# First loads in order of need, split scan and parameter buffers, eight early gates and an output projection begun by column block in a bidirectional encoder layer

## What was changed

- The loads of the tables (`lam`, `expo`, `vecs`, `kpos`) are issued behind the fourth norm, and those of `wus` behind the second x tile and the second norm, where all were issued at the start.
- The products that rotate the scanned states back go to the upper half of `Qt` and no longer to `Xt`.
- The parameters of `prep1` have two buffers (`PB`) by turns.
- The halo columns of the convolution branch are copied by one instruction for two columns.
- Eight S gates (those of odd m) are computed in stream D where it was six; their stores and those of `yc_d` carry a scheduling lag of 2 us where it was 4, and the gates use four staging tiles where they used two.
- In stream M the weight buffers are split: five for `w_s_up`, two for gates. The loads of `w_o` are released by other products.
- The output projection first computes all four column blocks for tiles 0 to 2, block by block, with three buffers of results, and then goes on tile by tile.

```diff
--- before.py
+++ after.py
...
 LO = 16512
 HI = 229376
 NPOS = (130, 258)
-EARLY = (1, 3, 5, 7, 9, 11)
+LATE = (0, 2, 4, 6, 8, 10, 12, 14)
+EARLY = (1, 3, 5, 7, 9, 11, 13, 15)
 
 TABLE_SET = {AF.Sqrt: "sqrt", AF.Exp: "exp", AF.Gelu_apprx_tanh: "gelu", AF.Sin: "silu", AF.Tanh: "silu", AF.Silu: "silu"}
 
...
         if i == 0:
             S.dma("sp", cb[:], cb_d, 114688, "cb", writes=["cb"])
             S.dma("sp", gpre[:], gains_d[0], 1048576, "gpre", writes=["gpre"])
-            S.dma("sp", lam[:], lam_d, 98304, "lam", writes=["lam_s"])
-            S.dma("sp", expo[:], cf_d[:, 0:1152], 589824, "expo", writes=["expo"])
-            S.dma("sp", vecs[:], vecs_d, 69632, "vecs", writes=["vecs"])
-            S.dma("sp", kpos[:], cf_d[:, 1152:1412], 133120, "kpos", writes=["kpos"])
-    for m in range(8):
-        S.dma("pool", flat(wus[:, m, :, :]), w_in[m], 1048576, "wus%d" % m, writes=[("wus", m)])
-
     def norm(i):
         kind, t = tiles[i]
         P = 32 if kind == "edge" else 128
...
             uproj(hTf[:, :, :], [("hTf", t, h) for t in range(4) for h in range(2)], (i - 12) // 4, 1)
 
     norm(0)
-    for i in range(5):
+    stage_a(0)
+    for m in range(8):
+        S.dma("pool", flat(wus[:, m, :, :]), w_in[m], 1048576, "wus%d" % m, reads=[("xin1", 0)] if m == 0 else [("small", 1)], writes=[("wus", m)])
+    for i in range(1, 5):
         stage_a(i)
 
 
     S.stream = "S"
+    for (dst, src, n, name) in ((lam, lam_d, 98304, "lam_s"), (expo, cf_d[:, 0:1152], 589824, "expo"), (vecs, vecs_d, 69632, "vecs"),
+                                (kpos, cf_d[:, 1152:1412], 133120, "kpos")):
+        S.dma("sp", dst[:], src, n, name, reads=[("small", 3)], writes=[name])
     tbK = S.tile("tbK", [128, 2, 18 * 64], F32, 146496)
     wtab = S.tile("wtab", [128, 2, 8 * 64], F32, 155712)
     sm = S.tile("sm", [128, 16, 64], F32, 208320)
...
     Vst = [S.tile("Vst%d" % i, [128, 2, 2, 4, 128], BF16, 189056 + 4096 * i) for i in range(2)]
     tA = S.tile("trA", [128, 1032], F32, 197248)
     tB = S.tile("trB", [128, 1032], I32, 201376)
-    pB = S.tile("pB", [128, 4, 128], F32, 205504)
+    PB = [S.tile("pB0", [128, 4, 128], F32, 205504), S.tile("pB1", [128, 4, 128], F32, 144192)]
 
     def prep1(b):
         p = b % 2
-        S.dma("sp", flat(pB[:]), pB_d[b], 262144, "pB", writes=["pB"])
+        pB, pk = PB[p], "pB%d" % p
+        S.dma("sp", flat(pB[:]), pB_d[b], 262144, pk, writes=[pk])
         cc = lambda i: mk(pB[:, i, :], [[16, 8], [0, 8], [1, 16]])
         aa = lambda v: mk(v, [[1, 8], [64, 8], [0, 16]], off=8 * b)
         v4 = lambda v: v.rearrange("p (a b c) -> p a b c", a=8, b=8)
...
         m1 = lambda i: flat(M1[p][:, i, :, :])
         ww = lambda i: flat(Wt[:, i, :, :])
         BR, BI, CR, CI = range(4)
...
         zs = mk(Pt[:], [[W, 2], [NP, 4], [1, 128]], off=k0 - 1)
         cs = mk(CO[d][:], [[0, 2], [NP, 4], [1, 128]], off=k0)
         ss = mk(SN[d][:], [[-W, 2], [NP, 4], [1, 128]], off=W + k0)
-        o3 = lambda t: t[:, 0:1024].rearrange("p (r a k) -> p r a k", r=2, a=4)
-        S.tt(o3(Xt), zs, cs, ALU.mult, 1024, PK + ["CO%d" % d], XK)
-        S.tt(o3(Qt), zs, ss, ALU.mult, 1024, PK + SK, ["Qt"])
-        S.tt(Gt[:, d, :, :, :].rearrange("p r a k -> p r (a k)"), Xt[:, 0:1024].rearrange("p (r k) -> p r k", r=2), swap(Qt, 512), ALU.add, 1024,
-             XK + ["Qt"], [("Gt", d)])
+        o3 = lambda o: Qt[:, o:o + 1024].rearrange("p (r a k) -> p r a k", r=2, a=4)
+        S.tt(o3(1024), zs, cs, ALU.mult, 1024, PK + ["CO%d" % d], ["Qt", "Qt_hi"])
+        S.tt(o3(0), zs, ss, ALU.mult, 1024, PK + SK, ["Qt"])
+        S.tt(Gt[:, d, :, :, :].rearrange("p r a k -> p r (a k)"), Qt[:, 1024:2048].rearrange("p (r k) -> p r k", r=2), swap(Qt, 512), ALU.add, 1024,
+             ["Qt", "Qt_hi"], [("Gt", d)])
 
     def out_stage(b):
         p = b % 2
...
             S.mms([(pg[:], wg[:, k, :], hT[:, k, cs], k == 0, k == 15, 512) for k in range(16)], [wgk] + HT, [pgk])
             S.act(TC[blk][:], pg[:], AF.Tanh, 512, [pgk, "hb"], ["tc%d" % blk], bias=hb[:, 16 + m:17 + m], scale=0.5)
             S.stt(YS[blk][:], TC[blk][:], 1.0, pc[:], ALU.add, ALU.mult, 512, ["tc%d" % blk, pck], ["ys%d" % blk])
-            S.dma("sp", yc_d[m][:, cs], YS[blk][:], 262144, "ys%d" % blk, reads=["ys%d" % blk], writes=[("yc_d", m, blk)], lag=4.0)
-    for m in EARLY:
+            S.dma("sp", yc_d[m][:, cs], YS[blk][:], 262144, "ys%d" % blk, reads=["ys%d" % blk], writes=[("yc_d", m, blk)], lag=2.0)
+    KEEP = list(zip(YS + TC, ("ys0", "ys1", "tc0", "tc1")))
+    for e, m in enumerate(EARLY):
         wg, wgk = wload(w_in[32 + m])
         for blk in range(2):
             cs = slice(512 * blk, 512 * blk + 512)
             pg, pgk = bank("d")
             S.mms([(pg[:], wg[:, k, :], hT[:, k, cs], k == 0, k == 15, 512) for k in range(16)], [wgk] + HT, [pgk])
-            S.act(YS[blk][:], pg[:], AF.Tanh, 512, [pgk, "hb"], ["ys%d" % blk], bias=hb[:, m:m + 1], scale=0.5)
-            S.dma("sp", gs_d[m][:, cs], YS[blk][:], 262144, "ys%d" % blk, reads=["ys%d" % blk], writes=[("gs_d", m, blk)], lag=4.0)
+            kt, kk = KEEP[(2 * e + blk) % 4]
+            S.act(kt[:], pg[:], AF.Tanh, 512, [pgk, "hb"], [kk], bias=hb[:, m:m + 1], scale=0.5)
+            S.dma("sp", gs_d[m][:, cs], kt[:], 262144, kk, reads=[kk], writes=[("gs_d", m, blk)], lag=2.0)
 
 
     S.stream = "M"
...
     GK = [("gT", b, g8) for b in range(8) for g8 in range(8)]
     g3 = S.tile("g3", [128, 8, NTOK], BF16, 179264)
     YR = [S.tile("yr%d" % i, [128, NTOK], F32, 195648 + 4096 * i) for i in range(4)]
-    WM = [S.tile("wm%d" % i, [128, 24, 128], BF16, 35904 + 6144 * i) for i in range(3)]
+    WS = [S.tile("ws%d" % i, [128, 8, 128], BF16, 35904 + 2048 * i) for i in range(5)]
+    WG = [S.tile("wg%d" % i, [128, 16, 128], BF16, 46144 + 4096 * i) for i in range(2)]
     TS = [S.tile("tsm%d" % i, [128, 512], F32, 54336 + 2048 * i) for i in range(4)]
     mgd = S.tile("mgd", [128, 16, NTOK], BF16, 64576)
     GS = [S.tile("gs%d" % i, [128, NTOK], F32, 162880 + 4096 * i) for i in range(2)]
...
 
 
     for m in range(16):
-        wi = m % 3
-        wb, wk = WM[wi], "wm%d" % wi
-        S.dma("pool", flat(wb[:, 0:8, :]), w_s_up[m], 524288, wk + "s", writes=[(wk, 0)])
+        wi, gi = m % 5, LATE.index(m) % 2 if m in LATE else 0
+        S.dma("pool", flat(WS[wi][:]), w_s_up[m], 524288, "ws%d" % wi, writes=["ws%d" % wi])
         yr, yk = YR[m % 4], ("yr%d" % (m % 4),)
         if m in EARLY:
-            gi = EARLY.index(m) % 2
-            gs, gk = GS[gi], ("gs%d" % gi,)
-            S.dma("sp", gs[:], gs_d[m], 524288, "gs%d" % gi, reads=[("gs_d", m, 0), ("gs_d", m, 1)], writes=[gk])
+            ei = EARLY.index(m) % 2
+            gs, gk = GS[ei], ("gs%d" % ei,)
+            S.dma("sp", gs[:], gs_d[m], 524288, "gs%d" % ei, reads=[("gs_d", m, 0), ("gs_d", m, 1)], writes=[gk])
         else:
-            S.dma("pool", flat(wb[:, 8:24, :]), w_in[32 + m], 1048576, wk + "g", writes=[(wk, 1)])
+            S.dma("pool", flat(WG[gi][:]), w_in[32 + m], 1048576, "wg%d" % gi, writes=["wg%d" % gi])
         S.dma("sp", yr[:], yc_d[m], 524288, "yr%d" % (m % 4), reads=[("yc_d", m, 0), ("yc_d", m, 1)], writes=[yk])
         for blk in range(2):
             cs = slice(512 * blk, 512 * blk + 512)
...
                 src, sk_ = gs[:, cs], gk
             else:
                 pg, pgk = bank("all")
-                S.mms([(pg[:], wb[:, 8 + k, :], hT[:, k, cs], k == 0, k == 15, 512) for k in range(16)], [(wk, 1)] + HT, [pgk])
+                S.mms([(pg[:], WG[gi][:, k, :], hT[:, k, cs], k == 0, k == 15, 512) for k in range(16)], ["wg%d" % gi] + HT, [pgk])
                 S.act(t[:], pg[:], AF.Tanh, 512, [pgk, "hb"], [tk], bias=hb[:, m:m + 1], scale=0.5)
                 src, sk_ = t[:], tk
             pc, pck = bank("all")
-            S.mms([(pc[:], wb[:, k, :], g3[:, k, cs], k == 0, k == 7, 512) for k in range(8)], [(wk, 0)] + G3, [pck])
+            S.mms([(pc[:], WS[wi][:, k, :], g3[:, k, cs], k == 0, k == 7, 512) for k in range(8)], ["ws%d" % wi] + G3, [pck])
             S.stt(t[:], src, 1.0, pc[:], ALU.add, ALU.mult, 512, [sk_, pck], [tk])
             S.stt(mgd[:, m, cs], t[:], 0.5, yr[:, cs], ALU.mult, ALU.add, 512, [tk, yk], [("mgd", m, blk)])
 
...
     for nb in range(4):
         for kq in range(4):
             S.dma("pool", flat(wo[:, nb, 4 * kq:4 * kq + 4, :]), w_o[nb][:, 2048 * kq:2048 * kq + 2048], 1048576, "wo%d" % nb,
-                  reads=[("mgd", max(0, 4 * nb + kq - 2), 0)], writes=[("wo", nb, kq)])
+                  reads=[("g3", 4 * nb + kq, 0) if nb < 2 else ("mgd", (6 if nb == 2 else 11) + kq, 0)], writes=[("wo", nb, kq)])
     gpost = S.tile("gpost", [128, D], F32, 162880)
     gfpre = S.tile("gfpre", [128, D], F32, 171072)
     S.dma("sp", gpost[:], gains_d[1], 1048576, "gpost", writes=["gpost"])
     S.dma("sp", gfpre[:], gains_d[2], 1048576, "gfpre", writes=["gfpre"])
```

(62 more changed lines are left out.)

## What the kernel has to compute

```python
h = rms_norm(h_stream, g_mix_pre)                       # (4, 2064, 2048)
u_s, x_c, b_c, c_c, gl_s, gl_c = split(h @ w_in)        # 1024 x4, 2048 x2 columns
# branch S: state-space model, complex diagonal, both directions, 64 groups
y_s = s5_bidirectional(u_s, lam, log_dt, b, c, d_skip)
y_s = gelu(y_s)
y_s = y_s * sigmoid(y_s @ w_glu + b_glu)
y_s = y_s @ w_s_up
# branch C: gated centred convolution of three taps
y_c = (b_c * centred_dwconv3(c_c * x_c, conv_w, conv_b)) @ w_c_up
# merge and output projection
merged = sigmoid(gl_s + gb_s) * y_s + sigmoid(gl_c + gb_c) * y_c
h_stream = h_stream + rms_norm(merged @ w_o, g_mix_post)
# feed-forward
gate, up = split(rms_norm(h_stream, g_ffn_pre) @ w_ffn_in)
h_stream = h_stream + rms_norm((silu(gate) * up) @ w_ffn_out, g_ffn_post)
```

## The kernel as it stood

| | us |
|---|---|
| median of 3 runs | 1941.4 (1941.2 to 1949.49) |
| profiled execution, its own time | 1945.09 |
| its span, slowest core (core 4) | 1944.0 |
| spans of the 8 cores | 1935.6 to 1944.0 |
| TensorE matmul busy | 1756.8 (90%) |
| VectorE busy | 705.7 (36%) |
| ScalarE busy | 495.3 (25%) |

### Its profile

The page is one execution under the profiler, slowest core; times in us unless marked ns, Lnnn a source line. Parts: engine busy times, 40 slices in busy tenths (PEclk is TensorE's granted clock), DMA queues, the critical chain, the costliest instruction groups (busy, mean ns, idle before and its releaser), DMA issues.

```text
span 1944.0 us, 24726 instructions; the slowest of 8 cores (1935.6 to 1944.0 us)
## 1 busy us (share of the span) xinstructions
PE 1756.8 (90%) x9451; PEld 838.3 (43%) x9616; DVE 705.7 (36%) x827; ACT 495.3 (25%) x946; POOL 116.0 (6%) x222
## 2 busy tenths in 40 slices
PE   0699999999899528899999999999999999999998
PEld 0354555544344213334444444444444444444443
DVE  2964369877677562223552000000000100001024
ACT  3553454554444422001432000000000000001010
POOL 0000000000000000111000000000000000000000
PEclk9999999999999859999999999999999999999999
DMA  9461464565566641998445353646555440434356
GB/s 224 151 184 34 83 91 73 83 112 107 113 124 122 134 109 56 204 207 179 153 151 113 67 87 65 117 73 109 96 85 99 83 72 27 89 67 82 78 142 220
DMA packets 84276, 216.94 MB, mean 112 GB/s; under 512 B 33952, under 2 KB 34464, under 8 KB 77344
## 3 DMA queue, kind: packets, MB, share of 16 engines
q0 software_dynamic: 31392, 121.65, 38.0%
q1 hardware_dynamic: 49600, 88.78, 14.8%
q10 hardware_dynamic: 3168, 4.92, 0.7%
HBM read 302.27 MB, written 34.67 MB: 173 GB/s over the span
## 4 chain that ended last, share of the span: by engine, by line
PE 79%; DMA 8%; DVE 6%; issue 4%; ACT 2%; SPq 1%; POOL 0%; DVEq 0%; ACTq 0%; POOLq 0%
PE ps L217 78%; DMA xin<-xseq 2%; DMA wm<-w_s_up 2%; DMA wr<-w_in 1%; SPq L211 1%; DMA gs_d<-ys 1%; PE ps L223 1%; DVE Pt L253 1%; DMA pB<-pB 1%; DVE Qt L239 1%; DVE Xt L239 1%; DVE ptmp L239 1%; DVE Wt L239 0%; DVE xs L242 0%; ACT Xt L233 0%
## 5 line engine op out<-in xcount | busy, mean ns | idle before, releaser
L217 PE MATMUL ps<-hN,wf 128*128 128x512 bf16 x2759 | 605.1, 379 | 3.0
L217 PEld LDWEIGHTS ps<-hN,wf 128*128 128x128 bf16 x2816 | 275.4, 98 | 331.8
L217 PE MATMUL ps<-hT,wr 128*128 128x512 bf16 (+1 forms) x1695 | 328.6, 350 | 20.7 <-DMA wr<-w_in 9.8
L217 PE MATMUL ps<-wfo,agr 128*128 128x512 bf16 x1380 | 302.6, 379 | 1.5
L239 DVE TENSOR_TENSOR agr<-ps,sgt 128x512 bf16<-128x512 f32 x88 | 60.8, 691 | 535.8 <-PE ps L217 535.8
L217 PEld LDWEIGHTS ps<-hT,wr 128*128 128x128 bf16 x1728 | 164.9, 98 | 170.9 <-issue 29.4
L217 PEld LDWEIGHTS ps<-wfo,agr 128*128 128x128 bf16 x1408 | 137.8, 98 | 166.1
L233 ACT ACTIVATE sgt<-ps 128x512 f32<-128x512 f32 x88 | 52.5, 597 | 535.1 <-PE ps L217 535.0
L217 PE MATMUL ps<-wo,mgd 128*128 128x512 bf16 x501 | 110.6, 379 | 0.8 <-DVE mgd L242 0.2
L239 DVE TENSOR_TENSOR facc<-ps,gp2a 128x512 f32<-128x512 f32 x24 | 16.6, 692 | 212.2 <-ACT sqj L233 151.6
L233 ACT ACTIVATE sqj<-ps 128x512 bf16<-128x512 f32 x32 | 19.1, 596 | 269.3 <-PE ps L217 267.6
(11 more groups left out here) (132 smaller groups left out, 1391.8 us busy)
## 6 DMA issues: line engine op xcount, KB each, us to landing
wf<-w_ffn_in POOLq DMA_DIRECT2D x88, 512.0 KB, 5.2
wr<-w_in POOLq DMA_DIRECT2D x46, 512.0 KB, 6.3
wfo<-w_ffn_out POOLq DMA_DIRECT2D x16, 1408.0 KB, 10.8
xin<-xseq SPq DMA_DIRECT2D x16, 1024.0 KB, 6.2
yc_d<-ys SPq DMA_DIRECT2D x32, 256.0 KB, 3.1
yr<-yc_d SPq DMA_DIRECT2D x16, 512.0 KB, 10.3
wo<-w_o POOLq DMA_DIRECT2D x16, 512.0 KB, 15.5
xr<-xseq SPq DMA_DIRECT2D x8, 1024.0 KB, 7.1
```

The source lines that it names most:

```text
L217: return lambda e: e.matmul(o, lhsT=l, rhs=r, start=st, stop=sp)
```

## Forecast, written ahead of the run

TensorE, busy 1756.8 of 1944.0 us, was taken to set the end, so only filling its idle stretches pays. Start -20, scan stage -25, gates -10, projection about 0: 1941.4 - 55 = 1886 us, within 1856 and 1918.

## Measured

New time over old: 0.9715, so faster.

The changed kernel takes 1889.99 us (median), the kernel before 1944.14 us beside it: ratio 0.9715, 95% interval 0.9683 to 0.9747. That is 54 us less by the medians; 1886 us was forecast. The profiled execution has a span of 1888.8 us on core 4, against 1944.0 us on core 4 before, so the two traces can be laid side by side.

The account below looks back on a forecast made before the run.

Parts of the forecast that it names:

- Start: First 60 us, paced by arrival of x: first norm near 15 us, first projection some 20 us earlier, stage A following; -20 us.
- The rival of the forecast: Tables held until fourth norm delay first scan some 15 us, saturated transfers eat gates' gain; about 1955 us; slower: 0.06.
- Scan stage: Scan chain sets the end at 660 to 740 us; second buffers save half of VectorE's 51.2 us of waits; -25 us.
- Gates: Merge stage: two more gates go into TensorE's idle stretch, 14.3 us at most; transfers saturated at 820 us, so -10 us.
- Output projection by column block: Output projection: late weights can land under it, but TensorE waits little there, so about 0.

## Looking back

### Why the prediction was right

The forecast was 55 us less by three terms: 20 at the start, 25 in the scan stage, 10 by the moved gates. Measured were 54 us (1944.14 to 1889.99 us), and each term is borne out by undoing its part alone. The main cause is the order of the first loads: with that alone put back the kernel takes 1925.14 us, 35 us more. Next come the two buffers, without which it takes 1919.73 us (30 more), and the two gates (1904.24 us with six early gates, 14 more). That the sum came within 1 us is in part luck: by stages the gains are 24.8, 25.9 and 4.7 us, and a start sized too small and a loss in the merge that was not foreseen cancel.

- **Start, -20 forecast.** Right in kind, too small. The last projection of u, the end of stage A in what follows, starts 24.8 us earlier, and the first block's output comes 30.3 us earlier (281.1 to 250.8 us). The detail was wrong: the forecast had the change bring the first norm to near 15 us, but its last step began at 14.9 us already, and the first tile was transposed at 17.36 us; the second tile's transpose came at 46.87 us and is at 21.17 us now. ScalarE waited for that second tile until 37.85 us, now until 15.24. In the first 70 us a load of x took a median of 19.3 us to land before and 11.1 us after (6.2 us over the whole kernel before). The Trainium skill, page "DMA: Bandwidth & Descriptors" (Queues, rings and completion order), says that each transfer engine goes round robin between the queues that have work. These landing times, long while eight weights stood in the other queue from the start, are in keeping with that. The tables stood ahead of the second tile in its own queue, and no run put back the weights or the tables alone, so which of them held it stays open.
- **The rival of the forecast**, tables that come too late and a first scan held back by 15 us, did not happen. VectorE first multiplied the parameters by the tables at 90.5 us where it was 60.3 us, and the first output still came 30.3 us earlier. Its price of 1955 us left out the 25 us of the scan stage without a reason.
- **Scan stage, -25 forecast** as half of two waits of VectorE, 28.3 us for the load of the parameters and 22.9 us for the refill of the tile `Xt`, which the products kept occupied. The stretch from the end of stage A to the merge (the first matmul of the GLU) became 25.9 us shorter, with 14 us of gates more in it. How the two share it was not as thought. The parameter buffer sets the interval between blocks: 63.8 us before, 61.0 after, 64.6 with one buffer again; seven intervals give 20 us, where 14 were counted. Writing the products elsewhere and so leaving `Xt` free gave 5.5 us, where 11 were counted, and once: from the end of stage A to the first output it is 66.3 us before, 60.8 after, still 60.8 with one parameter buffer, and 66.7 with the products in `Xt` again as well. In the first block of the kernel before 6.8 us lie between the last step of one direction (ended at 242.2 us) and the first of the next (249.0 us); in the changed one the two steps touch at 221 us. Summed over the stage, the wait for `Xt` did not shrink (31.6 us after).
- **Gates, -10 forecast** from 14.3 with a discount for saturated transfers. The discount was the mis-sized step: with six gates the stretch from the merge to the feed-forward layer is 296.1 us and with eight 282.1, so all 14.0 us are gained.
- **What the forecast missed** made up for it: with six gates that stretch is 9.3 us longer than before the change (286.8 us). TensorE waits 19.4 us for gate weights in it, where it waited 11.1 us for weights before. In the changed kernel the wait is 15.9 us, behind seven loads for the output projection. With those loads released as before the kernel took 1890.17 us: the wait went to a later gate. So the order of these loads is not the cause; transfers are at a share of 1.03 to 1.04 during the wait either way. Which other part of the change makes the stage longer was not tried. One candidate shows in GpSimd's timelines: with the split buffers the weights of two gates are issued ahead of the merge (658.46 and 660.83 us), where it was three (667.15, 668.18 and 681.69 us), and GpSimd then issues nothing until 719.23 us; the third gate's load at 723.80 us is the one that TensorE waits for.
- **Output projection by column block, 0 forecast.** Right: 1891.71 us without it.

Undoing the parts one by one costs 35, 30, 14 and 2 us, 81 in all, against 54 for the whole. The 9.3 us in the merge explain some; the rest means that the parts overlap. Which pair does was not run. With the loads put back stage A ended at 220.3 us, 5.5 later than before the change; that the instruction order is made anew for each kernel may be why, but this is not shown. The halo copies, the shorter lags and the split of the weight buffers were not undone alone.

### What to carry to other kernels

Look at the second and third tile of a pipeline, not only at the first: loads that are issued at the start and needed later can hold back those that the engines wait for, and the delay of that start travelled to the end here (30.3 us at the end of stage A, 32.9 us at the merge), because a chain followed it. When a chain sets the end, a buffer that removes a wait in each of its rounds pays by the number of rounds (2.8 us times 7 intervals), even though TensorE was 92 to 100% busy from 200 to 600 us. Work moved out of a stage with saturated transfers (a share of 1.03 to 1.04 here) can pay in full, but expect the wait for transfers to move rather than to vanish when its loads are only reordered.

### What the runs showed of the hardware

From 60 to 120 us the granted clock of TensorE is 0.83 in the changed kernel, where it reads 1.00 before, although TensorE is busy as long (47.09 against 47.90 us). In shorter stretches it reads 1.00 up to 66 us, 0.50 from 72 to 90 us and 1.00 again from 95 us on. TensorE stood idle for 4.29 us just ahead of 72.71 us and for 4.54 us ahead of 79.54 us; before the rise it worked without a gap from 86.68 us on. The sixteen transposes of one x tile took 1.87 us in the low stretch and 1.05 us after it:

```profile
72.71 1.87 PE L224 MATMUL ps<-cb,xs 128*128 128x128 bf16 x16 [4.29 <-DVE xs L243]
...
106.42 1.05 PE L224 MATMUL ps<-cb,xs 128*128 128x128 bf16 x16
```

But the transposes of the first four tiles took 1.86 to 1.87 us too, in both kernels (up to 68.90 us before, up to 31.28 us after), and there the granted clock reads 1.00. So at the start of these traces the reading of 1.00 does not show the speed, and 0.83 against 1.00 is no measure of a clock that the change lost; the durations have to be read beside it.

The Trainium skill, page "TensorE: Matmul & The Clock Gate" (Part 1), gives two levels, 1.2 and 2.4 GHz. The readings of 0.50 and 1.00 and the two durations of the same transposes agree with that.
